# Rotation factors for 128 positions, and a scan cut in two halves with a carried state

## What was changed

`phase` holds 128 positions instead of 256. The second 128 tokens use the same factors: their scan starts from the state after the first 128 tokens, turned forward by the 128th factor (`carried`). The doublings 16 to 32, 32 to 64 and 64 to 128 are done on VectorE alone for the first four groups; for the other twelve ScalarE does the multiplications (`turned`, 24 instructions for each doubling) and VectorE the additions (`combine_turned`). On TensorE `bu(0)` moves ahead of KK, `bu(1)` ahead of QI1, `y_out(0)` and `bu(2)` ahead of QI3, `y_out(1)` and `bu(3)` ahead of Q1, and `y_out(2)` ahead of S1.

```diff
@@ -103,11 +103,13 @@
             return v
 
 
-        phase = at(0, 2, NCH, T)
+        phase = at(0, 2, NCH, P)
+        turned_by_cos, turned_by_sin = [at((2 + n) * SW, 2, NCH - 4, P // 2) for n in range(2)]
         prod = [at(4 * SW + n * 1024, 4, T) for n in range(4)]
         grow = [mem[:, (4 + n) * SW:(5 + n) * SW] for n in range(2)]
         squares = at(6 * SW, KD, T)
-        state_re, state_im = at(6 * SW, 4, T), at(6 * SW + 1024, 4, T)
+        states = at(6 * SW, 2, 4, T)
+        state_re, state_im = states[:, 0], states[:, 1]
         prod_out = [at(7 * SW + n * 1024, 4, T) for n in range(4)]
         c_raw = at(7 * SW, 2, 512)
         c_tmp = [at(8 * SW + 512 * n, 512) for n in range(4)]
@@ -115,6 +117,7 @@
         b_blk = at(9 * SW + 1024, 2, 4, P)
         c_t = [at(10 * SW + 512 * n, 4, P) for n in range(3)]
         par = at(10 * SW + 1536, 24, NCH)
+        carried = at(10 * SW + 1920, 6, 4)
         x_g = at(11 * SW, KD, T)
         gate_s = at(11 * SW, KD, T)
         qi_t = at(12 * SW, 4, 2, T)
@@ -131,7 +134,6 @@
         wbuf = at(18 * SW, NBUF, SW)
         mixed = at(22 * SW, KD, T)
         x1 = at(23 * SW, KD, T)
-        turn = [at((16 if i < 2 else 22) * SW + 1024 * (i % 2), 4, 2, P) for i in range(4)]
 
         y_raw, y_gelu, glu_g = prod[2], prod[3], prod[0]
         y_ssm, y_att = state_re, state_im
@@ -210,7 +212,8 @@
         par_s, par_v = sem("par_s"), sem("par_v")
         x_g_ok, squared_x, sq_sum, mean_done, var_ok, root_ok, x_t_ok, u_ok = [sem(n) for n in (
             "x_g_ok", "squared_x", "sq_sum", "mean_done", "var_ok", "root_ok", "x_t_ok", "u_ok")]
-        half_ok, turn_ok, opened = sem("half_ok"), sem("turn_ok"), sem("opened")
+        grown, turn_ok, opened = sem("grown"), sem("turn_ok"), sem("opened")
+        carry_ok = sem("carry_ok")
         a3_done, a3_out = sem("a3_done"), sem("a3_out")
         turned0, turned0_out, turned1, turned1_out = [sem(n) for n in (
             "turned0", "turned0_out", "turned1", "turned1_out")]
@@ -512,14 +515,14 @@
                 ac.wait_ge(rot_done, JOB[name] + 1)
                 return bank_of(name)
 
-            def turned(i):
-
-                ac.wait_ge(half_ok, min(i, 1) + 1)
-                for a in range(4):
-                    j = 4 * i + a
-                    for n in range(2):
-                        ins = ac.activation(turn[i][:, a, n, :], phase[:, 1, j, 0:P], ACT.Copy,
-                                            scale=phase[:, 1 - n, j, P - 1:P])
+            def turned(nth):
+
+                n = 16 << nth
+                ac.wait_ge(grown, nth + 1)
+                for j in range(4, NCH):
+                    for r, dst in enumerate((turned_by_cos, turned_by_sin)):
+                        ins = ac.activation(dst[:, :, j - 4, 0:n], phase[:, :, j, 0:n], ACT.Copy,
+                                            scale=phase[:, r, j, n - 1:n])
                 ins.then_inc(turn_ok, 1)
 
             def evict(name, dst, src):
@@ -538,12 +541,11 @@
                 i.then_inc(*evict_mark(f"{letter}{n}"))
 
             turned(0)
+            turned(1)
             evict("KK", kk, pair)
-            turned(1)
+            turned(2)
             evict("QI0", qi_t[:, 0], pair)
-            turned(2)
             evict("QI1", qi_t[:, 1], pair)
-            turned(3)
             evict("QI2", qi_t[:, 2], pair)
             evict("QI3", qi_t[:, 3], pair)
             b = job("VW").rearrange("p (t c) -> p t c", t=TT)
@@ -749,7 +751,7 @@
             link(doubled(4))
             ve.wait_ge(mean_done, 1)
             ve.tensor_scalar(squares[:, 0, :], ps[:, 2, 0:T], EPS, None, ALU.add).then_inc(var_ok, 1)
-            link(doubled(8))
+            doubled(8).then_inc(grown, 1)
             ve.wait_ge(root_ok, 1)
             rstd_row = squares[:, 2, :]
             link(ve.reciprocal(rstd_row, squares[:, 1, :]))
@@ -763,21 +765,29 @@
             for n in range(4):
                 tt(x_t[:, 2 * n:2 * n + 2, :], x_g[:, 2 * n:2 * n + 2, :],
                    rstd_row.unsqueeze(1).to_broadcast([P, 2, T]), ALU.mult).then_inc(x_t_ok, 1)
-            link(doubled(16))
-            link(doubled(32))
-            doubled(64, 0, 4).then_inc(half_ok, 1)
+            def combine_turned(nth):
+
+                n = 16 << nth
+                ve.wait_ge(turn_ok, nth + 1)
+                low = slice(n, 2 * n)
+                tt(phase[:, 0, 4:NCH, low], turned_by_cos[:, 0, :, 0:n], turned_by_sin[:, 1, :, 0:n], ALU.subtract)
+                tt(phase[:, 1, 4:NCH, low], turned_by_cos[:, 1, :, 0:n], turned_by_sin[:, 0, :, 0:n],
+                   ALU.add).then_inc(grown, 1)
+
+            ve.wait_ge(grown, 1)
+            link(doubled(16, 0, 4))
+            combine_turned(0)
+            link(doubled(32, 0, 4))
             u_evict(1)
-            doubled(64, 4, NCH).then_inc(half_ok, 1)
-
-            def finish_phase(i):
-
-                ve.wait_ge(turn_ok, i + 1)
-                for a in range(4):
-                    j = 4 * i + a
-                    for n, op in ((0, ALU.subtract), (1, ALU.add)):
-                        ins = ve.scalar_tensor_tensor(phase[:, n, j, P:T], phase[:, 0, j, 0:P],
-                                                      phase[:, n, j, P - 1:P], turn[i][:, a, n, :], ALU.mult, op)
-                link(ins)
+            link(doubled(64, 0, 4))
+
+            def by_chunk(v):
+
+                return v.rearrange("p a (c t) -> p a c t", c=2)
+
+            def rotation(r, i):
+
+                return phase[:, r, 4 * i:4 * i + 4, :].unsqueeze(2).to_broadcast([P, 4, 2, P])
 
             def scale_c():
 
@@ -812,38 +822,54 @@
                 ve.scalar_tensor_tensor(ct[1], tv[2], -1.0, tv[3], ALU.mult, ALU.subtract).then_inc(c_ok, 1)
 
             def round_inputs(i):
-                er, ei = phase[:, 0, 4 * i:4 * i + 4, :], phase[:, 1, 4 * i:4 * i + 4, :]
-                bre, bim = ps[:, 4:8, 0:T], ps[:, 4:8, T:2 * T]
+                er, ei = rotation(0, i), rotation(1, i)
+                bre, bim = by_chunk(ps[:, 4:8, 0:T]), by_chunk(ps[:, 4:8, T:2 * T])
+                if i == 1:
+                    ve.wait_ge(grown, 4)
                 ve.wait_ge(bu_done, i + 1)
-                tt(prod[0], bre, er, ALU.mult)
-                tt(prod[1], bim, ei, ALU.mult)
-                tt(prod[2], bim, er, ALU.mult)
-                tt(prod[3], bre, ei, ALU.mult).then_inc(bu_used, 1)
+                tt(by_chunk(prod[0]), bre, er, ALU.mult)
+                tt(by_chunk(prod[1]), bim, ei, ALU.mult)
+                tt(by_chunk(prod[2]), bim, er, ALU.mult)
+                tt(by_chunk(prod[3]), bre, ei, ALU.mult).then_inc(bu_used, 1)
 
             def round_states(i):
-                er, ei = phase[:, 0, 4 * i:4 * i + 4, :], phase[:, 1, 4 * i:4 * i + 4, :]
+                er, ei = rotation(0, i), rotation(1, i)
                 ve.wait_ge(bu_used, i + 1)
                 tt(state_re, prod[0], prod[1], ALU.add)
                 tt(state_im, prod[2], prod[3], ALU.subtract).then_inc(w_ok, 1)
                 ve.wait_ge(w_ok, i + 1)
-                for a in range(4):
-                    j = 4 * i + a
-                    decay = par[:, MAG, j:j + 1].to_broadcast([P, T])
-                    for s in (state_re, state_im):
-                        ins = ve.tensor_tensor_scan(s[:, a, :], decay, s[:, a, :], 0.0, ALU.mult, ALU.add)
-                ins.then_inc(scanned, 1)
+                def scan_chunk(chunk, initial):
+
+                    t = slice(P * chunk, P * chunk + P)
+                    for a in range(4):
+                        decay = par[:, MAG, 4 * i + a:4 * i + a + 1].to_broadcast([P, P])
+                        for r in range(2):
+                            ins = ve.tensor_tensor_scan(states[:, r, a, t], decay, states[:, r, a, t],
+                                                        initial(r, a), ALU.mult, ALU.add)
+                    return ins
+
+                link(scan_chunk(0, lambda r, a: 0.0))
+                end = states[:, :, :, P - 1]
+
+                def last(r):
+                    return phase[:, r, 4 * i:4 * i + 4, P - 1].unsqueeze(1).to_broadcast([P, 2, 4])
+                tt(carried[:, 0:2], end, last(0), ALU.mult)
+                link(tt(carried[:, 2:4], end, last(1), ALU.mult))
+                tt(carried[:, 4], carried[:, 0], carried[:, 3], ALU.subtract)
+                tt(carried[:, 5], carried[:, 1], carried[:, 2], ALU.add).then_inc(carry_ok, 1)
+                ve.wait_ge(carry_ok, i + 1)
+                scan_chunk(1, lambda r, a: carried[:, 4 + r, a:a + 1]).then_inc(scanned, 1)
                 if i == 0:
+                    combine_turned(2)
                     scale_c()
                     ve.wait_ge(c_ok, 1)
-                if i < 3:
-                    finish_phase(i + 1)
                 ve.wait_ge(scanned, i + 1)
                 if i:
                     ve.wait_ge(y_done, i)
-                tt(prod_out[0], state_re, er, ALU.mult)
```

(25 more changed lines are left out.)

## The program it belongs to

```python
# per group: a = mag * (cos + i sin), a complex number per state; bu is linear in u
_, _, xr, xi = lax.associative_scan(_complex_scan_op, (a_re, a_im, bu_re, bu_im), axis=1)
y = einsum(xr, c_re) - einsum(xi, c_im) + d_skip * u
y = gelu(y); y = y * sigmoid(y @ w_glu + b_glu)
```

## The kernel as it stood

| | |
|---|---|
| three timed executions | 1134.17, 1134.82, 1134.95 us (median 1134.82) |
| profiled execution, span on the core | 1133.0 us (the three times above are of the same kernel; the profile lists none of its own) |
| busy: TensorE / VectorE / ScalarE | 1104.9 us (98%) / 358.8 us (32%) / 165.2 us (15%) |
| mean granted clock of TensorE | 0.999 of full speed |
| data moved by DMA | 437.28 MB, mean 386 GB/s |
| chain that ended last, shares of the span | TensorE 70%, DMA 16%, VectorE 4% |

### Its profile

The page is one execution under the profiler, slowest core; times in us unless marked ns, Lnnn a source line. Parts: engine busy times, 40 slices in busy tenths (PEclk is TensorE's granted clock), DMA queues, the critical chain, the costliest instruction groups (busy, mean ns, idle before and its releaser), DMA issues.

```text
span 1133.0 us, 13649 instructions
## 1 busy us (share of the span) xinstructions
PE 1104.9 (98%) x5558; PEld 482.7 (43%) x5558; DVE 358.8 (32%) x885; ACT 165.2 (15%) x381; POOL 0.7 (0%) x8
## 2 busy tenths in 40 slices
PE   9999999999999999999999999999999999999996
PEld 8878788833333333333333333333333333333332
DVE  7999993131221111111111111111122111111212
ACT  2410451221100000001100000000001000000002
POOL 0000000000000000000000000000000000000000
PEclk9999999999999999999999999999999999999999
DMA  8434577799999999999999999999999999999996
GB/s 341 150 135 145 229 303 285 320 360 429 427 428 433 430 433 431 430 433 433 430 433 433 430 433 433 430 433 433 430 433 432 432 433 432 430 426 426 429 424 252
DMA packets 26527, 437.28 MB, mean 386 GB/s; under 512 B 3200, under 2 KB 3456, under 8 KB 6144
## 3 DMA queue, kind: packets, MB, share of 16 engines
q1 hardware_dynamic: 26064, 436.05, 91.3%
q10 hardware_dynamic: 432, 0.79, 0.2%
HBM read 434.99 MB, written 1.05 MB: 385 GB/s over the span
## 4 chain that ended last, share of the span: by engine, by line
PE 70%; DMA 16%; DVE 4%; issue 1%; ACT 0%; another core or an unknown queue 0%; SPq 0%; DVEq 0%; ACTq 0%
PE ps L1500 32%; DMA mem<-in_w_moe 16%; PE ps L1542 15%; PE ps L1154 5%; PE ps L1463 5%; PE ps L1514 3%; PE ps L1392 2%; PE ps L1522 2%; PE ps L1454 1%; PE ps L1350 1%; DVE late L696 1%; DVE late L1089 1%; DVE late L1086 1%; DVE late L1087 1%; PE ps L1328 1%
## 5 line engine op out<-in xcount | busy, mean ns | idle before, releaser
L1500 PE MATMUL ps<-mem,late 128*64 128x512 f32 x2048 | 459.8, 596 | 9.2 <-DMA mem<-in_w_moe 9.2
L1500 PEld LDWEIGHTS ps<-mem,late 128*64 128x64 f32 x2048 | 141.4, 137 | 296.5 <-issue 286.8
L1086 DVE TENSOR_SCALAR late<-ps 128x256 f32<-128x256 f32 x64 | 27.2, 425 | 654.9 <-PE ps L1500 654.9
L1542 PE MATMUL ps<-mem,late 128*64 128x512 f32 x1024 | 227.3, 595 | 0.3 <-DMA mem<-in_w_moe 0.3
L1154 PE MATMUL ps<-mem 128*128 128x256 f32 x608 | 135.7, 382 | 0.1
L1542 PEld LDWEIGHTS ps<-mem,late 128*64 128x64 f32 x1024 | 70.8, 137 | 133.8 <-issue 132.4
L1154 PEld LDWEIGHTS ps<-mem 128*128 128x128 f32 x608 | 114.8, 191 | 19.4 <-issue 3.4
L1463 PE MATMUL ps<-late 64*128 64x512 f32 x256 | 63.6, 615 | 0.8 <-ACT late L660 0.8
L1446 PE MATMUL ps<-xs,late 128*64 128x512 f32 x256 | 60.4, 592 | 0.2 <-DVE late L696 0.2
L648 ACT ACTIVATE late<-late 128x256 f32<-128x256 f32 x32 | 13.3, 416 | 323.3 <-DVE late L1086 323.3
L696 DVE TENSOR_TENSOR mem<-mem 128x1024 f32<-128x1024 f32 (+8 forms) x88 | 59.9, 723 | 1.3
(11 more groups left out here) (169 smaller groups left out, 540.5 us busy)
## 6 DMA issues: line engine op xcount, KB each, us to landing
mem<-in_w_moe SPq DMA_DIRECT2D x66, 4096.0 KB, 34.3
mem<-in_w_moe SPq DMA_DIRECT2D x51, 2048.0 KB, 14.7
mem<-in_w_mix SPq DMA_DIRECT2D x26, 1024.0 KB, 5.6
mem<-in_w_moe SPq DMA_DIRECT2D x16, 1024.0 KB, 10.9
mem<-in_w_moe SPq DMA_DIRECT2D x4, 512.0 KB, 20.1
out<-xs SPq DMA_DIRECT2D x2, 512.0 KB, 3.5
mem<-in_x_t ACTq DMA_DIRECT2D x3, 256.0 KB, 4.8
mem<-mem SPq DMA_DIRECT2D x12, 64.0 KB, 2.3
```

What stands on the lines that cost most here:

```text
L1086: ve.tensor_scalar(gate_z[:, cols], z[:, 0], LIMIT, None, ALU.min).then_inc(gate_ok, 1)
L1500: i = pe.matmul(ps[64 * n:64 * n + SLOTS, half, :], h_sel[:, k % 4, k // 4, :], w[:, 512 * n:512 * n + 512], start=(k == 0 and half == 0), ...
L1542: i = pe.matmul(ps[64 * q:64 * q + SLOTS, 2, :], act_tile(k), w[:, 512 * q:512 * q + 512], start=(k == 0), stop=(k == KF - 1))
```

## Timing with the edit

New time over old: 1.0025, so close to no change.

The changed kernel took 1137.12 us (median of 18 executions, 1134.40 to 1138.94) against 1134.09 us for the kernel before (18 executions, 1132.92 to 1135.36). The ratio is 1.0025, with a 95% interval of 1.0019 to 1.0032: slower by about 2.8 us, a little more than the 0.2% that counts as a change here, though the lower end of the interval lies just under it. The profiled execution took 1138.06 us; its span is 1136.2 us.

What follows compares the result with a forecast made beforehand. TensorE was taken to bound the stretch between 44 and 70 us; its idle time, about 4.4 us against 2.12, was to add 2.3 us, giving 1137.1 us, between 1134.4 and 1139.0.

Steps and rivals of the forecast that it cites:

- VectorE reads round two by 57.7 us instead of 66.5: VectorE's reads of the second round's products out of PSUM, awaited by bu(2), were to end near 57.7 instead of 66.5.
- VectorE's doublings of four groups and its additions for the other twelve: On VectorE, four groups' doublings were to cost 4.4 us and the three combines 3.2, so 10.0 us go.
- the price that stood beside them: Estimate for VectorE's doublings and combines: 1.15 ns per element and about 0.07 us per instruction.
- The scans: On VectorE, sixteen half-length scans with four tiny multiplies and adds and two waits between them: about 1.2 us come back.
- TensorE gets to the same point 11.1 us sooner and waits 4.4 us: With QI3 and VW moved behind bu(2), TensorE reaches it at about 53.3, not 64.4, idling about 4.4 us against 2.12.
- TensorE's extra waiting is all that is passed on: 2.3 us: Only TensorE's added idle time at y_out(0) and bu(2) was to lengthen the kernel, by 2.3 us.
- The handing on itself: After bu(3) TensorE remains the later engine and the expert stage starts when it is done, passing the difference on.
- ScalarE's last batch: ScalarE's last 24 multiplies at 0.3 us were to end near 39, about a microsecond before VectorE comes, adding nothing.
- The way to the other side: VectorE's smaller instructions overlap better, round two is read by 53.3, the old wait goes too: 1132.7 us.

## Afterwards

### Why the prediction was right in its sum, in part by luck, and wrong in one step

The measured 1137.12 us is the forecast 1137.1, but that it agrees to the digit is luck: three errors cancel in it. The forecast was 2.3 us on top of 1134.82, the median of three executions; over 18 executions the kernel before took 1134.09, so the change cost 3.0 us by the medians. Of these, the longer waits are worth about 1.5 us and not the 2.3 forecast, and a loss of clock that the forecast did not have about 1.6. The main cause of the slowdown is that the new order of TensorE's jobs leaves it waiting for VectorE ahead of `y_out(0)`, the first round's output, and `bu(2)`, the third round's inputs (1.33 + 2.50 us where it waited 2.12 once), and that TensorE then runs at half clock for some 6 us. With one projection, QI3, put back ahead of the two, and nothing else touched, neither these waits nor the half clock were there and the kernel took 1133.15 us.

- **VectorE reads round two by 57.7 us instead of 66.5.** It ended at 57.66. VectorE's doublings of four groups and its additions for the other twelve were put at 4.4 and 3.2 us and took 4.5 and 3.4. These sizes do not come out of the price that stood beside them, though: 1.15 ns per element and 0.07 us per instruction give 3.9 and 3.5 us, nearly the same in sum. The scans were the less exact term, for which no row of a half-length scan stood: a round's two half scans and the carry took 6.3 us where the whole scans took 4.7 from start to next start, so 1.6 us came back and not the 1.2 forecast; VectorE had started 0.27 us sooner in this execution.
- **TensorE gets to the same point 11.1 us sooner and waits 4.4 us.** The mechanism was right, the size a little high: it waited 3.83 us. TensorE ran about 0.3 us later than in the profiled execution of before (`bu(1)` at 36.78, against 36.5 by taking QI1's 7.0 us off the 43.50 of before), and then arrived at 51.9. The extra waiting is 1.7 us and not 2.3.
- **TensorE's extra waiting is all that is passed on: 2.3 us.** This is the step that failed: `bu(2)` and QI3, behind the waits, were priced as if the clock stayed up. The granted clock went to 0.50 during the second wait and stayed there until 64 us, which cost 3.2 us in the profiled execution. With the gaps filled by matmuls whose result nothing reads, the work behind them beginning at the same time, the clock stayed at 1.00 and the kernel took 1135.50 us instead of 1137.12. So the waits are worth about 1.5 us on the median and the clock about 1.6 us, a rough split, since the 95% interval of the first runs from 0.6 to 2.6 us. The 18 executions fit it: the three with the lowest mean clock (0.995) took 1138.06 to 1138.94 us, the seven at 0.998 or 0.999 took 1134.40 to 1136.58. That suggests that the half clock does not last equally long in each and that the profiled one is among the worst; it is not shown, as only one of them has a trace and the mean does not say where the clock was low.
- **The handing on itself was right.** Against the profiled execution of before, the first expert started 4.72 us later in the changed kernel, 1.68 later with the gaps filled, 1.47 earlier with QI3 put back, 1.03 earlier with `bu(2)` alone put behind QI3 and 12.16 later with the new order over the old arithmetic. The same executions took 4.0, 1.5, -1.3, -1.0 and 11.8 us more than the median of before. From the first expert to the end of the span these five took 900.7 to 901.5 us, and the profiled execution of before 902.2: what is lost before the experts comes out at the end almost one for one. The stream of weights is held up with it: up to 236 us the DMA engines moved 237 GB/s on the mean against 245 before, by an estimate from these two 1.9 MB less, or 4.4 us at the 431 GB/s of the experts.
- **ScalarE's last batch ends about a microsecond before VectorE needs it.** It ended at 38.8 and VectorE came at 40.20. It cost nothing.
- **The way to the other side, round two read by 53.3.** It did not come: the reads ended at 57.66. With QI3 put back the old wait went by way of TensorE's order instead, but a new one of 1.08 us came up ahead of `bu(3)`, and the kernel took 0.9 us less than before, under the 0.2% that counts here.

The Trainium skill, "TensorE: Matmul & The Clock Gate", Part 1, section "What's actually happening", puts it that "the default state is throttled, and activity releases the throttle", with 1.2 and 2.4 GHz as the two states. The trace agrees on the states: from 50 to 76 us each window of 2 us of the changed kernel reads 1.00 or 0.50, but for the two in which the clock fell (0.83) and rose (0.96). By that rule the filled gaps should keep the clock up, and they did.

### What to carry to other kernels

When a job that another engine feeds is moved earlier, compare both arrivals, the producer's and the consumer's: here VectorE came 8.8 us sooner and TensorE 10.6 (at `y_out(0)` by 51.9 us instead of 62.5), so the wait grew although the producer got faster. Price a wait of TensorE with the work that follows it, too: here two short waits close together added 1.7 us of standing still and, in the profiled execution, 3.2 us of half clock behind them, and moving one independent projection in front of them removed both, at the price of one wait of 1.08 us further on. Look at the granted clock in small windows around a wait before explaining a longer matmul by anything else.

### What the runs showed of the hardware

Single waits of 1.08, 1.23 and 2.12 us left the clock at 1.00; 1.33 and 2.50 us with the `y_out(0)` matmuls (1.93 us) between them brought it to 0.50 in the profiled execution. With the new order over the old arithmetic it also fell to 0.50 during one wait of 4.59 us, and again behind 2.87 and 2.50 us with `y_out(0)` between them. A scan of 128 elements whose start value comes from memory took 0.39 us (8 in 3.12) against 0.33 (8 in 2.63) with a constant start. In the experts the weights came in at 431 GB/s from 300 to 1000 us, before and after. The Trainium skill, "DMA: Bandwidth & Descriptors", section "Where 436 GB/s comes from", names 435 GB/s for the ports into SBUF and about 358 for a core's share of HBM, and holds that the HBM side binds in transfers out of HBM. Here, with one core running, the measured rate out of HBM, 431, stood just under the former, so for this kernel the measurement decides.
